# First key weights of a decoder layer: two loads ahead of the input, or four between its slabs

## What was changed

The first key weights were loaded in two pieces: two slabs' channels (256 KB) ahead of input slabs 0 and 1, and the other six (768 KB) ahead of slabs 2 to 7. They are now loaded in four pieces of 256 KB, each ahead of the two slabs with the same channels. Each piece has a semaphore of its own (the last keeps the one that the whole chunk had), and ScalarE waits for the piece of the slice that it splits. The loads behind slab 7 stand in the same order.

```diff
-        s_w0 = sem("p_w_in_first_slice")
         s_w = [sem(f"p_w_in{u}") for u in range(len(homes))]
+        s_w0 = [sem(f"p_w_in_first_slice{s}") for s in range(SLICES - 1)] + [s_w[0]]
...
             sp.dma_start(gains[:, :, :], d["gains"]).then_inc(s_gain, 16)
-            sp.dma_start(w_raw[0][:, 0:KS, :], source(0)[:, 0:KS, :]).then_inc(s_w0, 16)
-            for k in range(2):
-                sp.dma_start(x_in[k], d["xT"][:, k, :]).then_inc(s_x[k], 16)
-            sp.dma_start(w_raw[0][:, KS:KT, :], source(0)[:, KS:KT, :]).then_inc(s_w[0], 16)
-            for k in range(2, KT):
-                sp.dma_start(x_in[k], d["xT"][:, k, :]).then_inc(s_x[k], 16)
+            for s in range(SLICES):
+                ks = slice(s * KS, (s + 1) * KS)
+                sp.dma_start(w_raw[0][:, ks, :], source(0)[:, ks, :]).then_inc(s_w0[s], 16)
+                for k in range(s * KS, (s + 1) * KS):
+                    sp.dma_start(x_in[k], d["xT"][:, k, :]).then_inc(s_x[k], 16)
             load(1)
             load(2)
...
             def split_slice(m, s):
                 l = load_of(*SPLIT_ORDER[m])
-                if m == 0 and s == 0:
-                    act.wait_ge(s_w0, 16)
+                if m == 0:
+                    act.wait_ge(s_w0[s], 16)
                 else:
                     act.wait_ge(*arrived(l))
```

## The computation

```
h = rmsnorm(x, mix_pre_norm)            # x: 1024 x 1024, float32
z = h @ w_in                            # queries, keys, values, gates
qa, ka = rope_partial(z_q), rope_partial(z_k)
o_a = differential attention (8 heads); o_b = three dilated groups (4 heads each)
m = sigmoid(g_a) * o_a + sigmoid(g_b) * (o_b @ w_b_up)
x = x + rmsnorm(m @ w_out, mix_post_norm)
x = x + rmsnorm(swiglu(rmsnorm(x, ffn_pre_norm)), ffn_post_norm)
```

## Baseline

| | us |
|---|---|
| median of 3 runs | 603.33 |
| range of the runs | 603.24 to 604.79 |
| profiled execution, span of its slowest core (core 4) | 601.4 |
| spans of the eight cores | 599.1 to 601.4 |
| TensorE busy in it | 584.9 (97%) |
| VectorE / ScalarE / GpSimd busy | 271.0 / 198.9 / 95.9 |
| mean DMA rate over the span | 205 GB/s |

### One profiled run, no edit

How to read it: one execution, slowest core, us unless ns; L and a number is a source line. 1 busy time by engine, 2 the same in 40 slices (tenths; PEclk the granted TensorE clock), 3 DMA queues, 4 the chain that set the end, 5 groups by cost and what they waited for, 6 DMA issues and landing times.

```text
span 601.4 us, 11804 instructions; the slowest of 8 cores (599.1 to 601.4 us)
## 1 busy us (share of the span) xinstructions
PE 584.9 (97%) x4816; PEld 531.2 (88%) x4816; DVE 271.0 (45%) x678; ACT 198.9 (33%) x445; POOL 95.9 (16%) x122
## 2 busy tenths in 40 slices
PE   6999999999999999999999999999999999999995
PEld 6999998888789888889788888888999999999995
DVE  2683886522365325642465425654553632221002
ACT  3873245234225223323243324324353310001110
POOL 4830201121123322232222211000000000000000
PEclk9898999999999999999999999999999999999999
DMA  8997437633257868789363625239987698888980
GB/s 233 308 299 251 142 28 230 188 116 120 87 174 214 171 213 236 219 223 267 141 200 105 212 101 176 87 108 308 275 286 242 204 292 286 279 286 290 292 271 37
DMA packets 34869, 123.24 MB, mean 205 GB/s; under 512 B 5776, under 2 KB 9520, under 8 KB 31824
## 3 DMA queue, kind: packets, MB, share of 16 engines
q1 hardware_dynamic: 25056, 83.33, 44.2%
q0 software_dynamic: 9760, 39.16, 22.1%
HBM read 119.97 MB, written 7.96 MB: 213 GB/s over the span
## 4 chain that ended last, share of the span: by engine, by line
PE 90%; DVE 4%; DMA 2%; ACT 2%; issue 2%; SPq 0%; DVEq 0%
PE p_z L953 18%; PE p_z L933 18%; PE m_b L1806 13%; PE m_b L1822 7%; PE p_z L1052 5%; PE p_z L923 4%; PE p_t L1003 4%; PE p_scores L988 3%; PE p_scores L860 2%; PE p_z L1039 2%; PE m_b L1786 2%; PE p_z L1020 2%; DMA p_prob<-xT 2%; PE p_scores L980 2%; PE p_t L994 1%
## 5 line engine op out<-in xcount | busy, mean ns | idle before, releaser
L953 PE MATMUL p_z<-p_whi,h_hi 128*128 128x256 f32 x336 | 98.1, 292 | 0.5 <-ACT p_val L1227 0.5
L953 PE MATMUL p_z<-p_wlo,h_hi 128*128 128x256 f32 x336 | 94.2, 280 | 0.0
L953 PE MATMUL p_z<-p_whi,h_lo 128*128 128x256 f32 x336 | 94.2, 280 | 0.0
L1806 PE MATMUL m_b<-m_h,ring 128*128 128x136 f32 x672 | 78.2, 279 | 0.0
L1806 PEld LDWEIGHTS m_b<-m_h,ring 128*128 128x128 f32 x672 | 78.0, 190 | 0.0
L933 PE MATMUL p_z<-h_hi,p_whi 128*128 128x344 f32 (+1 forms) x224 | 73.5, 328 | 0.0
L953 PEld LDWEIGHTS p_z<-p_whi,h_hi 128*128 128x128 f32 x336 | 63.2, 188 | 9.0 <-issue 4.5
L933 PE MATMUL p_z<-h_lo,p_whi 128*128 128x344 f32 (+1 forms) x224 | 71.1, 318 | 0.0
L933 PE MATMUL p_z<-h_hi,p_wlo 128*128 128x344 f32 (+1 forms) x224 | 71.0, 317 | 0.0
L953 PEld LDWEIGHTS p_z<-p_wlo,h_hi 128*128 128x128 f32 x336 | 63.3, 188 | 0.0
L953 PEld LDWEIGHTS p_z<-p_whi,h_lo 128*128 128x128 f32 x336 | 63.3, 188 | 0.0
(11 more groups left out here) (299 smaller groups left out, 910.9 us busy)
## 6 DMA issues: line engine op xcount, KB each, us to landing
ring<-w_own SPq DMA_DIRECT2D x90, 512.0 KB, 5.0
p_raw<-w_sections SPq DMA_DIRECT2D x13, 1024.0 KB, 8.3
old_win_sample<-state_win POOLq DMA_DIRECT2D x8, 512.0 KB, 9.1
p_kT<-w_sections SPq DMA_DIRECT2D x3, 1024.0 KB, 12.5
p_pages<-xT SPq DMA_DIRECT2D x4, 516.0 KB, 14.6
p_prob<-w_sections SPq DMA_DIRECT2D x2, 1024.0 KB, 7.1
p_pages<-w_sections SPq DMA_DIRECT2D x2, 1024.0 KB, 7.2
p_raw<-w_own SPq DMA_DIRECT2D x4, 512.0 KB, 5.2
```

The costliest lines, as they stand in the source:

```text
L953: mm = nc.tensor.matmul(z[:, 0:CW], a[:, k, tok], b[:, k, :], start=(k == 0 and part_ == 0), stop=(k == KT - 1 and part_ == 2))
L1806: mm = nc.tensor.matmul(out, w[:, k * P:(k + 1) * P], h2[:, k, :], start=(k == 0), stop=(k == KT - 1))
```

## On the chip

Run time stayed within half a per cent, up by 0.42%.

| | us |
|---|---|
| kernel before, median of 7 runs (range) | 603.24 (602.12 to 605.56) |
| with the change, median of 7 runs (range) | 605.19 (604.31 to 608.47) |
| ratio, 95% interval | 1.0042 (1.0024 to 1.0060) |
| profiled execution, span of its slowest core | 603.4 (core 5) |
| spans of the eight cores, mean | 601.8 (before 600.3) |

The medians differ by 1.95 us. The ratio follows the means of the seven runs (606.01 against 603.46 us) and stands for 2.5 us of slowdown.

The account below looks back on a forecast made before the run. The prediction took the cores to be fed by their loads where the change acts. The key product of section 1 starts 2.1 us earlier, so 603.3 - 2.1 = 601.2 us; likeliest 601.3 us, in 600.0 to 603.2 us.

Parts of the forecast that it names:

- Slab 2 comes 2.4 us earlier: First keys: 256 KB instead of 768 KB of weights pass ahead, so slab 2 lands at 12.1 us instead of 14.51 us.
- TensorE starts on it at about 13.5 us: First keys: TensorE takes up slab 2 at about 13.5 us instead of 15.90 us, almost without a gap.
- the first keys near 27.1 us: TensorE meets the wait for slab 6 with its backlog worked off and leaves the first keys near 27.1 us, not 30.04 us.
- The half clock goes, worth 1.2 us: First keys: the 2.4 us at granted clock 0.50 behind the wait for slab 2 should go, worth about 1.2 us.
- Slab 6 ... lands when it did: First keys: all weights and six slabs still stand ahead of slab 6, so ScalarE's wait until 21.42 us stays.
- The next key weights land at 28.98 us: Section 1: same bytes ahead, landing unchanged; with 2.19 us splitting and 0.3 us, key product at 31.5 us instead of 33.65 us.
- From the key product on TensorE is busy to the end and keeps its gain: From section 1's key product to the end: buffers and loads move along, so the 2.1 us gained stays, giving 601.2 us.
- The other side: Loads: more issues and shorter pieces make them less dense; over 2.1 us slip ends the gain, 3 us gives 604.2; slower 0.06.

## Review

### Why the forecast of 601.3 us was wrong

**The main cause.** The changed kernel is 2.5 us slower (ratio 1.0042, 1.0024 to 1.0060) above all because the weight pieces between the slabs make the slabs behind them late: the last slab landed at 25.39 us instead of 23.28 us on the mean of the cores, and at 28.5 us on the slowest one. With the four pieces kept and only the old order put back, it landed at 23.39 us, and the ratio fell to 1.0017 (1.0007 to 1.0027). So the order is worth about 1.5 us of the 2.5 us (the two intervals overlap at their ends, so the size is rough). By the mean span of the eight cores it is worth 0.8 us of 1.8 us (601.74, 600.98 and 599.91 us). The rest, 1.0 us, stays with four pieces in the old order, and its cause is open.

The lateness becomes time because TensorE has to stand for it: with the change it was idle for slab 6 on six of eight cores, 0.86 us on the mean and 2.24 us on the slowest, and on none before. A kernel with three pieces, in which slab 7 landed at 24.68 us, had this on one core only and took 1.0006 of the time before.

**Slab 2 comes 2.4 us earlier: right. TensorE starts on it at about 13.5 us: wrong for the core that was read.** ScalarE took the slab up 2.31 us earlier there, but TensorE started on it at 15.49 us, 0.41 us earlier than before (15.90), still busy with the first two slabs. On the mean of the eight cores ScalarE was 2.67 us earlier and TensorE 1.74 us (14.92 against 16.66 us). From 15.49 us six slabs of 2.12 us each would have ended at about 28.2 us, an estimate from the products of this core; so even with slab 6 on time it would not have left the first keys near 27.1 us. That 2.4 us came out close is in part luck: the sum took the 516 KB of slab 2 as all that came in from 12.02 to 14.51 us, which is 212 GB/s, while the profile of the kernel before has 317 GB/s there:

```profile
12.02:14.51 2.49, 1.42 (x9) 1.09 (x7) 0.69 (x1) 0.63 (x1) 0.00 (x0) 1.00 0.99 317
```

**The half clock goes, worth 1.2 us: half right.** The stretch at 1.2 GHz from 15.9 to 18.3 us is at 2.4 GHz with the change. But half-clock stretches came elsewhere, and there are eleven of 3.4 us ahead of 60 us in the profiled execution, as before. What differs is where they lie. Ahead of 30 us, where TensorE can make up for part of them in its waits, there are six instead of eight. Around 49 us, where it has none, five cores had one instead of three, and the mean loss of the cores grew by 0.38 us across it. Whether that comes of the change or of chance a single pair of executions does not show. Over all runs a core lost 3.5 us to the clock against 3.4 us before (one minus the granted clock, times the span), but the slowest core of a run lost 5.4 us against 4.5 us. So the 1.2 us did not come, and on the core that sets the time the clock may have taken up to 0.9 us.

**"Slab 6 ... lands when it did": this is the step that failed.** It rested on bytes alone: the same bytes stand ahead of slab 6, so it lands at the same time. The bytes were the same, the time was not. Slab 6 came 1.56 us later on the core that was read. On the mean of the cores ScalarE took it up 2.05 us later, and slab 7 landed 2.1 us later. The first packet behind slab 7 started at 20.3 us on the mean, before at 20.5 us: read as the spread of a core's DMA engines, the fastest is as fast as ever, and the slowest finishes slab 7 2.1 us later. A slab has landed when its last packet has, so this spread, 2.80 us before and 5.08 us with the change, counts in the landing of the last slabs. The Trainium skill, "DMA: Bandwidth & Descriptors", section "Queues, rings and completion order", has one copy split over up to 16 rings, each on an engine of its own, whose descriptors are consumed in ring order. Its section "Two DMAs through the same engine are not ordered" says that nothing orders DMAs across the 16 engines. By both, a queue of loads is begun in its order on each engine, while nothing keeps the engines in step; the packets of load 1 that start 5 us before slab 7 is complete agree.

**The next key weights land at 28.98 us: failed for the same reason.** They are the weights of the key products of section 1. They came 1.40 us later on that core, and the last of their packets at 30.67 us instead of 29.30 us on the mean. The rest of this step held to 0.1 us: 30.38 + 2.19 + 0.3 = 32.87 us for the key product, measured 32.79 us.

**From the key product on TensorE is busy to the end and keeps its gain: right from 54 us on, not ahead of it.** What a core had won or lost at 54 us it kept to its last product. Ahead of that, TensorE waited at the next query product, at about 42 us, for ScalarE, 0.30 to 0.65 us on five cores (0.64 us on the core that was read), where one core did before. On the mean of the cores the loss grew from 0.38 us at the key product to 0.70 us behind that wait, and to 1.08 us behind the half-clock stretches around 49 us. At the very end the last steps of the Sync engine came 0.36 us later on the mean, with four pieces in either order.

**The other side** was named with its condition: if the loads slip by over 2.1 us the gain is gone, and at 3 us of slip 604.2 us. That was given 6 in 100. They slipped by 1.4 to 2.1 us on the mean and by over 3 us on the slowest core, and the metric is the slowest core. Its reason was less dense loads; what the traces show is above all a wider spread. In the kernel before the eight cores already had their last slab between 22.0 and 24.9 us: a forecast of the slowest of eight has to ask what the change does to that spread, not to one core. It grew to 24.1 to 28.5 us.

**What stays open.** Why weights between slabs make the last slabs late. Short packets alone do not (512 packets of 2048 B in the old order, slab 7 at 23.39 us; 768 of 1024 B, 23.55 us). All cores reading the same megabyte does not (a copy for each core, 25.48 us). The rate from 4 to 20 us is 268 to 276 GB/s in the kernels with weights between later slabs and 279 to 286 GB/s in those without, too small a difference for all of the 2.1 us. The trace does not say on which of the 16 engines a packet ran. Nor is the 1.0 us settled that stays with the four pieces in the old order, apart from the 0.35 us at the end.

### What to carry to other kernels

A landing time is not the bytes ahead divided by the rate. Where one queue feeds a chain, moving a load forward by cutting it and setting the pieces between others can cost the loads behind more than it gives the one ahead: here 1.74 us won at slab 2, 2.1 us lost at slab 7. What a late load costs depends on how much later TensorE wants it than it could have it: about 2.3 us at slab 6 in the kernel before. Take the landing of the *last* load of the chain as a term of its own, read it on every core, and give the forecast the spread of the cores, since the slowest one is timed.

### What was not expected of the hardware

- The DMA rate of a core fell from 301 to 271 GB/s (12 to 18 us, mean of eight cores) at a DMA share of 0.94 to 0.99, with nothing changed but where 768 KB of weights stand in the queue and in how many pieces. From 4 to 20 us it fell from 284 to 273 GB/s. With the change the four odd cores had 259, 251, 234 and 240 GB/s from 12 to 18 us and the even ones 300, 305, 288 and 292; before, odd and even ones lay between 287 and 317. In the execution with own copies odd and even cores did not part in this way (305, 220, 239 and 351 against 246, 301, 288 and 296).
- A packet of 2048 B took 127 to 135 ns on the mean of a core with four pieces in the old order, 140 to 188 ns when slabs stood between all of them. In the kernel before, the one piece of this size, at the start of the queue, took 121 to 250 ns a packet.
- The last steps of the Sync engine came 0.36 us later with four pieces, 0.20 us with three, and 0.02 us with seven (one of 256 KB and six of 128 KB).
